# Expert, spill and combine stages as one program per engine; sums and transposes moved into earlier stages

### What is the reference?

```python
# attention, compressed branch: blocks of keys plus positions through a small MLP
k_cmp = gelu((kc_tok[:, :, cmp_idx] + cmp_pos_k).reshape(B, G, n_cmp, -1) @ cmp_k_w1) @ cmp_k_w2   # v_cmp alike
p_c = masked_softmax(q @ k_cmp.T * scale, cmp_end[None, :] <= t[:, None])
imp = einsum('bgrqn,nm->bgqm', p_c, overlap)     # summed over 4 heads, then top 8 blocks
# state-space layer
y = gelu(scan(u) ...)
y = y * sigmoid(y @ w_glu)
out = y @ w_out
# mixture of experts
a = silu(h @ w_gate[e]) * (h @ w_up[e])
routed[tok] += (a @ w_down[e]) * g               # 6 of 64 experts for each token
x = layer_norm(alpha * x + routed + shared)
```

### What was edited?

1. Experts, spill and combine are one block. The first spill block's weights are loaded into slot 0 as a 65th expert, and its tokens are gathered before the last four results are stored, whether or not there is a spill block. The combine's reads wait on semaphores for the stores.
2. The position sums of compress (16 additions) are made by GpSimd in the stick stage, one after every third unit, and the key weights are loaded there. In compress the sum over 4 heads goes from VectorE to GpSimd, and one multiplication is merged into the mask's.
3. The scan's steps transpose their result and start the gate: 4 of the 16 gate pieces are accumulated, one contraction chunk in each step. To make room the scan's ends (`ps_e`), outputs (`ps_y`), rates and states (`st`) have one buffer in place of two. The out stage computes the other 12 gate pieces, then all output products.

```diff
+    def load(sp, b):                       # spill
+        e = sp.value_load(M.spill[0:1, 1:2] if is_first(b) else ...)
+        for k, w in enumerate((M.w_gate, M.w_up, M.w_down)):
+            sp.dma_start(M.w[:, 0, k, :], M.rows(w, e)).then_inc(w_in, 16)
+    def sync(sp):
...
+        sp.wait_ge(experts_mm, NE - TURN + 1)
+        load(sp, 0)
+        blocks(sp, body)
+    def tensor(pe):
...
+        pe.wait_ge(experts_act, NE)
+        pe.wait_ge(experts_dve, NE)
+        blocks(pe, body)
+    def sync(sp):                          # combine
...
+        sp.wait_ge(experts_mm, NE)
+        sp.wait_ge(spill.loaded, 48)
+        sp.wait_ge(all_landed, 1)
+        sp.wait_ge(spill.done, 1)
+        for i in range(NT):
+            for k in range(2):
+                sp.dma_start(rows[:, i, k, :], sum_rows[k][i]).then_inc(rows_in[i], 16)
@@ stage_experts, GpSimd
             turns(pool, steps)
+            spill.gather_first(pool)
             for s in range(TURN):
                 back(NE // 2 - 2, s, NE - TURN + s + 1)
             for k in range(2):
                 pool.wait_ge(stored[k], 16 * (NE // 2))
+            pool.wait_ge(back_ticked, NE + 1)
+            pool.memset(start[:, :], 0.0).then_inc(all_landed, 1)
+            spill.gpsimd(pool)
@@ stage_stick, GpSimd
+                if n % 3 == 2:
+                    k = n // 3
...
+                    head.add_pos(pool, keep, k // 8, k % 8).then_inc(head.kpos_done, 1)
+                    pool.wait_ge(head.kpos_done, k + 1)
@@ stage_compress, GpSimd
+            for i in range(NT):
...
+                pool.tensor_tensor(pairs[:, :, :, :], p[:, :, 0:2, :], p[:, :, 2:4, :], ALU.add).then_inc(paired, 1)
+                pool.wait_ge(paired, i + 1)
+                pool.tensor_tensor(psum4[:, i % 2, :, 1:NCMP + 1], pairs[:, :, 0, :], pairs[:, :, 1, :], ALU.add).then_inc(heads_added, 1)
@@ stage_compress, VectorE
-                then(dve.tensor_tensor(e, e, wide(st[:, 2, :]), ALU.mult))
...
-                dve.tensor_tensor(p, e, mcmp[:, i, 1, :].unsqueeze(1).to_broadcast([P, 8, NCMP]), ALU.mult).then_inc(p_done, 1)
+                dve.scalar_tensor_tensor(out=p, in0=e, scalar=mcmp[:, i, 1, 0:1], in1=wide(st[:, 2, :]), op0=ALU.mult, op1=ALU.mult).then_inc(p_done, 1)
...
-                then(dve.tensor_reduce(psum4[:, :, 1:NCMP + 1], p.rearrange("p (g r) n -> p g n r", g=2), AX, ALU.add))
+                dve.wait_ge(heads_added, i + 1)
@@ stage_ssm_scan, TensorE
+            def turned(s):
+                pe.wait_ge(y_done, 2 * (s + 1))
+                for j in range(L):
+                    x = pe.transpose(ps_y[:, j // 4, (j % 4) * P:(j % 4 + 1) * P], y[:, j, :], ident[:, :])
+                x.then_inc(yt_mm, 1)
+            def gates(s, f0):
+                pe.wait_ge(yt_done, 2 * s + 1)
...
+                for f in range(f0, f0 + 2):
+                    x = pe.matmul(glu.ps_z[:, f, :], glu.first[:, s, f * P:(f + 1) * P], yT[:, s, 0:512], start=(s == 0), stop=(s == NS - 1))
...
             for s in range(NS):
                 within(s)
+                if s + 1 < NS:
+                    ends(s + 1)
                 before(s)
-                if s + 2 < NS:
-                    ends(s + 2)
+                if s:
+                    gates(s - 1, 0)
+                turned(s)
+                if s:
+                    gates(s - 1, 2)
```

More of the change, by code:

```diff
@@ L405, in keep_attention, with __init__, add_pos, stage_stick @@
     return k
-def stage_stick(nc, stick, sums, keep):
+class CompressHead:
+    def __init__(self, nc, ctx):
+        m = Stage(nc, ctx, "ch")
+        self.kpos = ctx.enter_context(nc.sbuf_tensor("ch_kpos", [P, 2, 2, 16, NCMP], F32, side="right"))
+        self.w1k = ctx.enter_context(nc.sbuf_tensor("ch_w1k", [P, 16, 256], F32, side="right"))
+        self.pos = ctx.enter_context(nc.sbuf_tensor("ch_pos", [P, 2, 16], F32, side="right"))
+        self.pos_in, self.w1k_in, self.kpos_done = m.sem("pos_in"), m.sem("w1k_in"), m.sem("kpos_done")
+    def add_pos(self, eng, keep, kind, part):
+        odd, g, late = part // 4, part // 2 % 2, part % 2
+        h = slice(odd * HD, (odd + 1) * HD)
+        src = keep["kcT"] if kind == 0 else keep["vcT"]
+        v = src[h, g, :].rearrange("p (n r) -> p r n", r=16)[:, odd::2, :]
+        return eng.tensor_tensor(self.kpos[h, kind, g, 8 * late:8 * late + 8, :], v[:, :, late:late + NCMP],
+                                 self.pos[h, kind, 8 * late:8 * late + 8].unsqueeze(2).to_broadcast([HD, 8, NCMP]), ALU.add)
+def stage_stick(nc, stick, sums, keep, head, pos_k, pos_v, k_w1):
     with ExitStack() as ctx:
@@ L473, in _ @@
             sp.dma_start(masks[:, :, :], stick).then_inc(const_in, 16)
+            for i, pp in enumerate((pos_k, pos_v)):
+                with nc.allow_non_contiguous_dma(reason="2048 elements"):
+                    sp.dma_start(head.pos[:, i, :], pp.rearrange("(i two) d -> (two d) i", two=2)).then_inc(head.pos_in, 16)
+            sp.dma_start(head.w1k[:, :, :], k_w1.rearrange("(i p) f -> p i f", p=P)).then_inc(head.w1k_in, 16)
             sp.wait_ge(zeros_ready, 1)
@@ L657, in _ @@
         def _(sp):
[L658 to L662, removed]
+            sp.dma_start(w1v[:, :, :], v_w1.rearrange("(i p) f -> p i f", p=P)).then_inc(w1v_in, 16)
             for a in range(2):
@@ L1209, in _ @@
                 dve.wait_ge(x_in[i % 2], 16 * (i // 2 + 1))
[L1210 removed]
+                yy = hand.tile(i)
                 dve.scalar_tensor_tensor(out=yy, in0=xr[:, i % 2, :], scalar=ALPHA, in1=ps_y[:, i % 2, :],
@@ L1530, in _ @@
             then(dve.tensor_scalar(spillf[:, 1:], spillf[:, 1:], float(NE - 1), None, ALU.min))
-            then(dve.tensor_copy(M.spill[:, :], spillf[:, :]))
+            then(dve.tensor_copy(M.spill[:, 0:1 + NSPILL], spillf[:, :]))
             for n in range(AHEAD):
@@ new lines, in combine_programs, with tensor, scalar, vector @@
+def combine_programs(nc, ctx, M, g, b, sum_rows, h_out, banks, experts_mm, all_landed, spill):
+    m = Stage(nc, ctx, M.name + "c")
+    DEEP = 4
+    rows = M.w[:, :, :, :].rearrange("p s a b -> p (s a b)")[:, 0:2 * NT * D].rearrange("p (i k d) -> p i k d", i=NT, k=2)
+    g_sb, b_sb = m.sb("ln_g", [P, D]), m.sb("ln_b", [P, D])
+    stats = m.sb("stats", [P, 2, 2, 6])
+    mv = m.sb("mv", [P, 2, 2])
+    inv, rstd = (m.sb(n, [P, 2, 1]) for n in ("inv", "rstd"))
+    ps = banks[:, :, :].rearrange("p (i a) d -> p i (a d)", a=2)
+    (gb_in, summed, centred, var_ready, rstd_ready, tile_done, dve_step, stored) = (m.sem(n) for n in
+        "gb_in summed centred var_ready rstd_ready tile_done dve_step stored".split())
+    rows_in = [m.sem(f"rows_in{i}") for i in range(NT)]
+    def sync(sp):
+        sp.dma_start(g_sb[:, :], g.partition_broadcast(P)).then_inc(gb_in, 16)
+        sp.dma_start(b_sb[:, :], b.partition_broadcast(P)).then_inc(gb_in, 16)
+        sp.wait_ge(experts_mm, NE)
[5 more added lines that the diff above has]
+                sp.dma_start(rows[:, i, k, :], sum_rows[k][i]).then_inc(rows_in[i], 16)
+        for i in range(NT):
+            sp.wait_ge(tile_done, i + 1)
+            sp.dma_start(h_out[i], M.tile(i)).then_inc(stored, 16)
+        sp.wait_ge(stored, 16 * NT)
+    def tensor(pe):
+        for i in range(NT):
+            pe.wait_ge(rows_in[i], 32)
+            if i >= DEEP:
+                pe.wait_ge(centred, i - DEEP + 1)
+            for half in range(2):
+                own = slice(half * 512, (half + 1) * 512)
+                for k, x in enumerate((M.tile(i), rows[:, i, 0, :], rows[:, i, 1, :])):
+                    x = pe.matmul(ps[:, i % DEEP, own], M.ident[:, :], x[:, own], start=(k == 0), stop=(k == 2))
+            x.then_inc(summed, 1)
+    def scalar(act):
+        for i in range(NT):
+            act.wait_ge(var_ready, i + 1)
+            act.activation(rstd[:, i % 2, :], inv[:, i % 2, :], ACT.Sqrt).then_inc(rstd_ready, 1)
+    def vector(dve):
+        step = [0]
+        def then(ins):
+            step[0] += 1
+            ins.then_inc(dve_step, 1)
+            dve.wait_ge(dve_step, step[0])
+        def measure(i):
+            y, s = ps[:, i % DEEP, :], i % 2
+            dve.wait_ge(summed, i + 1)
+            dve.bn_stats(stats[:, s, 0, :], y[:, 0:512])
+            then(dve.bn_stats(stats[:, s, 1, :], y[:, 512:1024]))
+            then(dve.bn_aggr(mv[:, s, :], stats[:, s, :, :].rearrange("p a b -> p (a b)")))
+            then(dve.tensor_scalar(inv[:, s, :], mv[:, s, 1:2], LN_EPS, None, ALU.add))
+            dve.reciprocal(inv[:, s, :], inv[:, s, :]).then_inc(var_ready, 1)
+        def scale(i):
+            y, s = M.tile(i), i % 2
+            dve.scalar_tensor_tensor(out=y, in0=ps[:, i % DEEP, :], scalar=mv[:, s, 0:1], in1=g_sb[:, :], op0=ALU.subtract, op1=ALU.mult).then_inc(centred, 1)
+            dve.wait_ge(centred, i + 1)
+            dve.wait_ge(rstd_ready, i + 1)
```

(55 more changed lines are left out.)

558 lines of the change are left out of this document (242 added, 316 removed).

### Where does the old version spend its time?

The page is one execution under the profiler, slowest core; times in us unless marked ns, Lnnn a source line. Parts: engine busy times, 40 slices in busy tenths (PEclk is TensorE's granted clock), DMA queues, the critical chain, the costliest instruction groups (busy, mean ns, idle before and its releaser), DMA issues. The chain is left out here.

```text
span 3565.3 us, 34088 instructions
## 1 busy us (share of the span) xinstructions
PE 3267.0 (92%) x11305; PEld 1711.2 (48%) x11305; DVE 1184.3 (33%) x2527; ACT 669.7 (19%) x1238; POOL 657.9 (18%) x867
## 2 busy tenths in 40 slices
PE   8999987799999999999999598589899999999976
PEld 4445443754447544444444245544464444444432
DVE  0013334765444422222121374912363221222114
ACT  1012443176401111111111022110010111111100
POOL 0011324011100022222222016600001222222210
PEclk9999998599998999999999799799999999999988
DMA  3011302000212399999997533031116999999964
GB/s 120 24 44 64 134 1 57 4 1 1 84 65 87 130 340 343 348 346 338 348 345 262 190 84 65 30 119 48 71 46 236 345 344 343 351 339 333 344 209 154
DMA packets 165791, 636.06 MB, mean 178 GB/s; under 512 B 44916, under 2 KB 60084, under 8 KB 115380
## 3 DMA queue, kind: packets, MB, share of 16 engines
q1 hardware_dynamic: 126996, 529.47, 39.7%
q0 software_dynamic: 38688, 105.19, 11.2%
HBM read 564.32 MB, written 105.91 MB: 188 GB/s over the span
## 5 line engine op out<-in xcount | busy, mean ns | idle before, releaser
L1649 PE MATMUL m1e_ps_gu<-m_w,m1e_xT 128*128 128x512 f32 x1024 | 462.6, 595 | 1.2 <-DMA m_w<-in_l_w_up 0.9
L1649 PE MATMUL m0e_ps_gu<-m_w,m0e_xT 128*128 128x512 f32 x1024 | 462.5, 595 | 1.0 <-DMA m_w<-in_l_w_up 0.8
L1649 PEld LDWEIGHTS m1e_ps_gu<-m_w,m1e_xT 128*128 128x128 f32 x1024 | 185.8, 191 | 187.8 <-issue 186.7
L1649 PEld LDWEIGHTS m0e_ps_gu<-m_w,m0e_xT 128*128 128x128 f32 x1024 | 185.8, 191 | 187.8 <-issue 185.7
L1248 POOL DMA_INDIRECT m_work<-h,m_idx x128 | 133.4, 1042 | 663.7 <-DVE m_idx L1245 631.5
L1672 PE MATMUL m0e_ps_y<-m_w,m0e_aT 128*128 128x512 f32 x512 | 230.2, 592 | 1.0 <-DVE m0e_aT L1749 1.0
L1672 PE MATMUL m1e_ps_y<-m_w,m1e_aT 128*128 128x512 f32 x512 | 230.2, 592 | 1.0 <-DVE m1e_aT L1749 1.0
L298 PE MATMUL proj_ps_mm<-proj_w,proj_xT 128*128 128x512 f32 (+1 forms) x512 | 198.8, 544 | 0.0
L1672 PEld LDWEIGHTS m1e_ps_y<-m_w,m1e_aT 128*128 128x128 f32 x512 | 97.2, 190 | 123.1 <-issue 123.1
L1672 PEld LDWEIGHTS m0e_ps_y<-m_w,m0e_aT 128*128 128x128 f32 x512 | 97.2, 190 | 123.1 <-issue 123.1
L298 PEld LDWEIGHTS proj_ps_mm<-proj_w,proj_xT 128*128 128x128 f32 x512 | 95.6, 190 | 90.3 <-issue 85.1
(11 more groups left out here) (526 smaller groups left out, 4760.6 us busy)
## 6 DMA issues: line engine op xcount, KB each, us to landing
m_w<-in_l_w_gate SPq DMA_DIRECT2D x129, 1024.0 KB, 8.3
m_w<-in_l_w_up SPq DMA_DIRECT2D x129, 1024.0 KB, 17.8
m_w<-in_l_w_down SPq DMA_DIRECT2D x129, 1024.0 KB, 22.2
sums<-sb_zeros SPq DMA_DIRECT2D x32, 512.0 KB, 5.7
m_w<-sums SPq DMA_DIRECT2D x32, 512.0 KB, 11.9
proj_w<-in_l_w_in SPq DMA_DIRECT2D x5, 2048.0 KB, 8.1
h<-m0h_acc SPq DMA_DIRECT2D x16, 512.0 KB, 2.7
ao_xr<-in_x SPq DMA_DIRECT2D x8, 512.0 KB, 4.0
```

The source lines that it names most:

```text
L1649: x = pe.matmul(ps_gu[:, s % 2, :], xT[:, s % 2, c, :], M.gu(s, c), start=(c == 0), stop=(c == KC - 1))
```

### What were the times without the change?

| what | value |
|---|---|
| median of 3 runs | 3572.17 us |
| profiled execution: its time / its span | 3567.09 us / 3565.3 us |
| TensorE busy / VectorE / ScalarE / GpSimd | 92% / 33% / 19% / 18% of the span |
| mean granted TensorE clock | 0.949 |
| stick, last product to first product of compress | 594.6 to 616.45 us |
| compress, one query tile on VectorE | 8.17 us (of it L795 0.68, L802 1.04) |
| scan, one step on VectorE | 13.0 us |
| scan, one step on TensorE | L2464 3.8, L2444 2.5, L2454 2.05 us |
| last product of the scan to first of z (L2589) | 2327.6 to 2343.3 us |
| the same VectorE operation (L2531), alone / beside GpSimd | 0.68 / 1.53 us |

### What did the forecast say?

TensorE is 92% busy, but the change was valued by the seams where it stands still: -27 - 12 - 17 - 10 + 3 - 28 = -91 us, from 3572 to 3481 us, range 3455 to 3515 us.

### Faster or slower?

Change in run time: -2.9%.

The changed kernel took 3472.94 us (median of 4 runs) against 3571.81 us for the kernel before (4 runs); the ratio is 0.9705, with a 95% interval of 0.9663 to 0.9746: 99 us less than before. One of the four executions took 13704 us, for no reason that a trace shows; the ratio leaves it out, and the other three took 3456 to 3473 us, with 3472.71 us as their median. The profiled execution took 3472.71 us, with a span of 3470.9 us, 94.4 us less than the span before.

What follows compares the result with a forecast made beforehand.

Steps and rivals of the forecast that it cites:

- Layer 1, experts to combine: Last expert's copy to the combine's first read: spill transposes start about 21 us sooner, meeting gone some 6 more; -27 us.
- the meeting's end: Layer 1 seam: the meeting after the spill chain falls away, some 6 us, while the chain itself stays.
- Layer 0, experts to combine: Seam without a spill block, last store 1963.02 to first read 1980.78; a store needs about 5 us to land; -12 us.
- -17 us for the position sums: Compress: TensorE's wait of 21.8 us for the position sums goes, but some 5 us of start-up stay.
- -10 us in the tiles: Compress: eight query tiles lose 0.68 and 1.04 us each on VectorE, 14 us, but GpSimd slows some operations.
- +3 us in the stick stage: Stick stage: 16 additions of 1.9 us go into GpSimd's gaps, at a cost of 3 us.
- giving back 4 of 14 us: Compress tiles: 14 us off VectorE counted as only -10, since GpSimd beside it slows some operations.
- Scan and out: Scan, its seam and out stage: gate pieces -27 us, longer steps +4, seam of 15.7 us about 5 shorter; together -28.
- +4 us for eight steps: Scan: about 13.5 us of TensorE work against VectorE's 13.0, so single buffers grow each step by about 0.5 us.
- a quarter of 110.3: Out stage: a quarter of the gate's 110.3 us moves into the scan, 27 us.
- The way to the other side: Scan: one buffer makes TensorE and VectorE alternate, eight steps of 26.5 for 13.0 us, about 3585 us; slower had chance 0.02.

### Why was the prediction right?

The forecast was 3481 us, from 3455 to 3515; measured were 3473 us, 99 us less than before. The main cause of the outcome is that work and transfers which stood between stages, with TensorE idle, were put where TensorE or the queues had room: of the 94 us by which the profiled execution got shorter 85 were idle time of TensorE. The three parts alone saved 34 us (experts, spill and combine merged), 40 us (scan and out) and 22 us (compress), 96 us in all. With the gate pieces alone moved back out of the scan the stretch from the scan to the next stage took 21 us more, and with the first spill block alone fetched late the kernel took 3493 us, 20 us more.

Point by point, with what was forecast first:

- **Layer 1, experts to combine: -27 us; measured -20 us.** The spill block's transposes started 20.6 us sooner (forecast 21). The rest was mis-sized: the meeting's end was forecast to give 6 us, but between the last store's start and the first read of the sums 9.0 us were left of 12.0, so 3.0 us. Half of what stayed is VectorE's walk through the eight empty turns of the loop over further spill blocks; with the loop skipped whole the first read came 4.8 us sooner. The kernel before has such a loop at the same place, so by its code the 7.6 us from VectorE's last write at 3497.31 to the first read, which the forecast took for the meeting, held a walk too; how long it was there no trace shows. Also the spill block's products, from their transposes to the copy of their result, took 20.8 us in place of 18.7, at a granted clock of 0.75 in place of 0.82; over the eight traces they took 17.6 to 21.2 us with no regard to the edit. And from the first read to the first statistics it took 1.4 us more.
- **Layer 0, experts to combine: -12 us; measured -12.6 us** to the first statistics. The first read follows the start of the last store by 6.0 us, where the forecast had about 5; the stretch from the statistics to the scan took 1.2 us more than before.
- **Compress: -17 us for the position sums, -10 us in the tiles, +3 us in the stick stage; measured -20, -7 and 0.** The 16 additions fitted into GpSimd's gaps in the stick stage, which ended at 594.5 us in place of 594.7, and took 1.27 us each, not 1.9, the price that they had with VectorE adding beside GpSimd. In the tiles the forecast had a wrong reason for giving back 4 of 14 us: VectorE's operations did not slow down beside GpSimd there. A steady tile went from 8.17 to 7.2 us, not down by 1.72, since VectorE, which had never paused in it, now waited 0.75 us for ScalarE. That -10 came out near -7 is so in part luck. The sum of the three was forecast as -24 and measured as -27 us.
- **Scan and out: -28 us; measured -35 us.** Here a term of the sum was mis-sized. The forecast gave a step 13.5 us of TensorE work and from it +4 us for eight steps, and the steps stayed at 13.0 us. It added up the durations in the trace before, and these were those of products at a granted clock of 0.76: 3.8 us for the products with the states. In the changed kernel the clock over the scan is 0.89, in a step at 1.00 the same products take 2.06 us and all the old products of a step 6.0 in place of 8.35 us, and TensorE is done after 10.2 us; in steps with a slower part it takes 11.7 to 11.9 us, still under 13.0. The forecast had let the new work grow the step and overlooked that new work in the gaps also changes the price of the old: with the gate pieces taken out of the scan, and all else as in the changed kernel, the clock was 0.81, and putting in some 23 us of gate products made TensorE busy only 12 us longer. The out stage gave 28.8 us where 27 were forecast; a quarter of 110.3 is 27.6, and two waits of 1.41 us before its output products are gone, now that all gate pieces come first, while the first 64 gate products in it took 29.4 us, 1.8 more than at the full clock.
- **The way to the other side**, TensorE and VectorE taking turns because of single buffers, for 108 us more, did not come about: VectorE was busy 12.83 of 13 us in a step before and after, and seven steps spanned 87.9 and 87.8 us. With one buffer TensorE was still done with all products of a step before VectorE had the next states, by 0.3 to 2.8 us.

The misses partly cancel: 7 us too much at one seam, 7 us too little in scan and out, 3 us too little in compress and stick, and 3 us lost in the selected stage, the attention stage behind compress, which the change leaves alone. The last is chance, as that stage lasted 237.0 us before, 240.0 after, 236.8 with compress alone changed, and 239.7 with scan and out alone changed. That the total came within 8 us of the forecast is so in part luck.

### What carries over to other kernels?

Idle time at the seams between stages is counted from the trace, from the last useful instruction to the first of the next stage, and it is worth nearly its full length when the next stage's inputs can be fetched or made earlier: of 22.2 us from the last expert's copy to the spill block's transposes 20.6 went, 16.3 by the early fetch and 4.3 by the merge without it. When work goes into the gaps of TensorE and the granted clock rises with it (0.75 to 0.89 over the scan here), the durations of the trace before overprice the old work (8.35 against 6.0 us in a step). When an engine without a pause is relieved, the next one soon limits: 1.72 us taken off a tile gave 0.97. A run-time loop with no turn to do isn't free where another engine waits for what stands behind it: one condition around it took 4.8 us off the seam.

### What did the runs show of the hardware?

**The router's products have two prices, by chance.** The 128 products of the router, 128x64 each, spanned 14.2 us (275 ns each) or 25 to 26 us (421 ns each), in code that none of the kernels changed. In layer 0 they were slow in the kernel before, the changed one and three of the experiments, and fast in the other three; in layer 1 slow in two of the eight. The windows view of the kernel before in layer 0, and of the kernel with compress alone changed in the same stage:

```profile
1080.00:1100.00 20.00, 18.31 (x98) 17.74 (x97) 2.26 (x4) 3.08 (x4) 0.00 (x0) 0.65 0.57 241
1100.00:1120.00 20.00, 20.00 (x72) 15.19 (x72) 7.88 (x70) 1.88 (x2) 0.00 (x0) 0.67 0.00 0
```
```profile
1052.00:1072.00 20.00, 18.21 (x153) 17.27 (x151) 2.99 (x5) 3.67 (x5) 0.00 (x0) 1.00 0.67 280
1072.00:1092.00 20.00, 20.00 (x53) 9.52 (x53) 18.00 (x102) 2.48 (x3) 0.00 (x0) 1.00 0.00 0
```

TensorE issues them without a gap in both, and the mean granted clock of the first window is 0.65 in one and 1.00 in the other. In the kernel before the clock was 1.00 from 1080 to 1084.7, in the transposes just before the products, and 0.50 from 1090 on; it stayed there until some products of the shared expert, 128x512 each, had run, and was 0.96 from 1113 to 1116. Each such stage is worth 12 us. Two of them could make 24 of the 32 us between 3551 and 3584 us, where the 18 runs of the kernel before lie; the longest of these has the lowest mean clock (0.943, against 0.954 in the shortest), but there is no trace of each, so that this is the cause of the spread is not shown. The Trainium skill, page "TensorE: Matmul & The Clock Gate", section "What's actually happening", calls the number of matmuls that run slowly before the clock rises run-variable. These rows agree in that the same products in the same code come at either price. The same section's "activity releases the throttle" they don't bear out for this stage: by the profile TensorE was busy without a pause for 26 us, and the clock stayed at 0.50 to the end of the small products.

**An empty turn of a run-time loop.** Between two writes of VectorE 4.38 us went by with a loop of eight turns with a false condition between them, and 0.17 us when one condition skipped the loop. If the turns carry all of it, that is an estimate of 0.5 us each (4.38 / 8); the number of turns was not varied.
